# Attention steps with their projection unit whole, ahead of the turned output

**Trace summary.** How to read it: one execution, slowest core, us unless ns; L and a number is a source line. 1 busy time by engine, 2 the same in 40 slices (tenths; PEclk the granted TensorE clock), 3 DMA queues, 4 the chain that set the end, 5 groups by cost and what they waited for, 6 DMA issues and landing times.

```text
span 2154.8 us, 33803 instructions; the slowest of 8 cores (2139.0 to 2154.8 us)
## 1 busy us (share of the span) xinstructions
PE 1970.8 (91%) x14020; PEld 1171.9 (54%) x14020; DVE 790.1 (37%) x1445; ACT 435.2 (20%) x807; POOL 96.8 (4%) x175
## 2 busy tenths in 40 slices
PE   1239899998999999999989999999999999999997
PEld 1225567676656666654446666445666644566543
DVE  2353456777703112248841111332111133211178
ACT  2311122565541111104650000000000000001022
POOL 1100001000000000000000000000000000000000
PEclk9989999998999999999999999999999999999998
DMA  9996576658373585584346996325494432544522
GB/s 193 219 185 106 111 138 114 117 92 137 63 167 68 95 151 99 98 171 161 138 108 115 187 178 159 66 53 90 68 169 69 66 71 46 100 71 78 94 103 117
DMA packets 51558, 249.44 MB, mean 116 GB/s; under 512 B 10472, under 2 KB 20328, under 8 KB 23920
## 3 DMA queue, kind: packets, MB, share of 16 engines
q0 software_dynamic: 28448, 171.51, 47.4%
q1 hardware_dynamic: 22960, 75.77, 10.9%
HBM read 392.60 MB, written 30.88 MB: 197 GB/s over the span
## 4 chain that ended last, share of the span: by engine, by line
PE 78%; DMA 11%; DVE 6%; issue 2%; ACT 2%; SPq 0%; POOL 0%; DVEq 0%; ACTq 0%; POOLq 0%
PE quad L632 58%; PE quad L719 6%; DMA ring<-wa 5%; PE quad L940 4%; PE quad L852 3%; DMA xs<-xin 2%; PE quad L731 1%; DVE tW L1507 1%; PE quad L642 1%; DMA conD<-CB 1%; PE quad L782 1%; DVE XR L1629 1%; ACT mergedT L1171 1%; DMA XP<-gluD 1%; DVE tmp L1620 1%
## 5 line engine op out<-in xcount | busy, mean ns | idle before, releaser
L632 PE MATMUL quad<-mergedT,ring 128*128 128x384 bf16 x4224 | 692.2, 327 | 7.0 <-ACT mergedT L1171 6.0
L632 PEld LDWEIGHTS quad<-mergedT,ring 128*128 128x128 bf16 x4224 | 413.2, 98 | 282.7 <-issue 12.1
L632 PE MATMUL quad<-ring,hT 128*128 128x512 bf16 x1152 | 249.0, 379 | 0.0
L632 PE MATMUL quad<-uT,ring 128*128 128x384 bf16 x1344 | 223.5, 329 | 4.4 <-ACT sg L1134 4.4
L632 PEld LDWEIGHTS quad<-ring,hT 128*128 128x128 bf16 x1152 | 112.7, 98 | 135.7
L632 PEld LDWEIGHTS quad<-uT,ring 128*128 128x128 bf16 x1344 | 132.3, 98 | 93.6 <-issue 8.0
L642 PE MATMUL quad<-csT,ring 128*128 128x17 bf16 x1536 | 46.8, 173 | 124.2 <-DMA ring<-wa 64.0
L719 PE MATMUL quad<-uT,ring 128*128 128x384 bf16 (+2 forms) x864 | 149.7, 332 | 0.0
L1586 DVE TENSOR_TENSOR hT<-quad,tA 128x384 bf16<-128x384 f32 x66 | 36.8, 558 | 306.0 <-PE quad L632 299.6
L1586 DVE TENSOR_TENSOR hT<-quad,tB 128x384 bf16<-128x384 f32 x66 | 36.8, 558 | 300.1 <-PE quad L632 300.0
L1196 ACT ACTIVATE tA<-quad 128x384 f32<-128x384 f32 x66 | 32.4, 491 | 557.6 <-PE quad L632 557.6
(11 more groups left out here) (204 smaller groups left out, 1958.6 us busy)
## 6 DMA issues: line engine op xcount, KB each, us to landing
ring<-w POOLq DMA_DIRECT2D x75, 1024.0 KB, 10.6
ring<-wa POOLq DMA_DIRECT2D x48, 1024.0 KB, 17.3
ring<-wgt POOLq DMA_DIRECT2D x16, 1024.0 KB, 12.4
xs<-xin SPq DMA_DIRECT2D x10, 1024.0 KB, 14.3
XS<-xin SPq DMA_DIRECT2D x9, 1024.0 KB, 6.0
x1D<-XS SPq DMA_DIRECT2D x9, 1024.0 KB, 3.8
XR<-x1D SPq DMA_DIRECT2D x9, 1024.0 KB, 6.0
ring<-wbr POOLq DMA_DIRECT2D x8, 1024.0 KB, 9.0
```

The costliest lines, as they stand in the source:

```text
L632: ins = e.matmul(out, lhsT=lhsT, rhs=rhs, start=(i == 0), stop=(i == len(pairs) - 1))
```

**Timings so far.**

| what | value |
|---|---|
| median of 3 runs | 2157.26 us (2151.36 to 2221.32) |
| profiled execution | 2156.29 us; span of its slowest core 2154.8 us |
| TensorE matmul, busy share of the span | 91% |
| VectorE, ScalarE | 37%, 20% |
| attention stage, 394 to 594 us: TensorE, VectorE, ScalarE busy | 177.3, 149.0, 113.7 us of 200 |
| TensorE's waits there: for a weight load / a free bank read by VectorE (sample blocks) / the normalised output | 7.3 (1 time) / 4.1 (3) / 4.0 (4) us |
| granted TensorE clock, mean of the core | 0.983 |

**Computes.**

```
u = layer_norm(x) * (1 + sc1) + sh1
proj = jnp.dot(u, w_in)
q, k, v, glu_a, glu_b, gate_a, gate_b = jnp.split(proj, SPLITS, axis=-1)
...
# attend: 128-query blocks, each against its own and the previous key block
s = jnp.einsum('bnqhgd,bnkhd->bnhgqk', qb, kk, preferred_element_type=jnp.float32) * ATTN_SCALE
...
p = sink_softmax(jnp.where(valid[None, :, None, None], s, NEG), sinks)
o = jnp.einsum('bnhgqk,bnkhd->bnqhgd', p.astype(vv.dtype), vv)
...
merged = jax.nn.sigmoid(gate_a) * jnp.dot(attn, w_br_attn) + jax.nn.sigmoid(gate_b) * jnp.dot(conv, w_br_conv)
```

**Change tried.** All 16 matmuls of a step's projection unit are issued together, after the scores and ahead of `turn_o`; none is left behind it. Small pieces that some steps carry (a gate row, a conditioning column block, the statistics) stay between the unit and `turn_o`. The numbers of matmuls and the banks stay the same.

```diff
                 projs = [a for kind, *a in PIECES[n] if kind == "proj"]
                 for a in projs:
-                    proj_half(*a, range(0, 8))
+                    proj_half(*a, range(0, 16))
                 for kind, *a in PIECES[n]:
                     if kind == "row":
                         gate_row(*a, (6, 7))
...
                 if n >= 1:
                     pe.wait_ge(dve_done, ("free", ("O", n - 1)))
                     turn_o(n - 1)
-                for a in projs:
-                    proj_half(*a, range(8, 16))
```

**Effect.** Slower: a run takes 0.52% more time than it did.

The changed kernel takes 2166.28 us (median of 6 runs) against 2154.32 us for the kernel before, and the ratio of the two is 1.0052 (95% interval 1.0039 to 1.0065), about 11 us. The changed kernel took 2163.15 to 2166.4 us.

What follows compares the result with a forecast made beforehand. TensorE (91% busy) was taken to bound the kernel. Prompt steps 8.0 us plus sample steps 3 us less 0.8 us given back made about +10 us on 2156: 2166 us, between 2157 and 2175.

Steps and rivals of the forecast that it cites:

- what bounds the stage and which way it goes: Attention stage: TensorE bounds it, working 177.3 of 200 us; moving eight matmuls ahead of the output's turn makes the kernel slower.
- The 0.35 us per prompt step: Prompt steps: turn to values takes 0.90 us with nothing behind the turn, against 0.55 us beside the eight matmuls.
- the doubt that it was peculiar to the unit-free step: Strongest opposing case: extra 0.35 us is an artefact, the copy hides under transposes; about 2154 us, no separate chance given.
- 23 x 0.35 = 8.0 us: Prompt blocks: 23 steps with a unit turn one, each losing 0.35 us as values wait for the copy; 8.0 us.
- three steps, about 3 us: Sample steps: moving the half ahead delays the turn by about 1.3 us, less where VectorE was busy; about 3 us.
- what is given back: Attention stage: normalised output gets 1.3 us more cover before its turn; under 1 us gained, 0.8 us in the sum.
- that later stages only shift: Behind the attention stage: nothing else changes, units end about 0.15 us earlier and later stages shift whole.

**Why the prediction was right, with two terms mis-sized.**

**The main cause.** The half unit behind the turned output was the cover under which another engine read that output out of the PSUM bank that the next values matmuls write. With the unit whole ahead of the turn TensorE meets that readout bare, and behind the longer of the waits its clock falls as well. The attention stage grew by 12.1 us per core in the profile (4.0 us up to the turn of the probabilities of unit 31, the last prompt unit, and 8.1 us from there to the first gate matmul behind the stage), the kernel by 11 us (2166.28 us, ratio 1.0052). The bank is shown by giving the turned output one of its own in an otherwise changed kernel. 13 turned outputs of prompt blocks got a bank apart from the values (the projection units of q kept to one bank instead of two for it). Behind them the distance from one turn of the probabilities to the next went from 5.05 to 4.71 us in steps with nothing but a unit, and it stayed at 5.05 us where the bank was still shared; of the 7.6 us of waits in the sample steps 2.55 us were left when two outputs of three got other banks. That it is a fixed time is shown by putting only 3 of 16 matmuls behind the turn: 4.71 us in every prompt step with a unit. The whole kernel's time bears the cause out for the sample steps, where other banks made it 2158.14 to 2158.5 us. It doesn't for the prompt steps, where the kernel with own banks took 2164.7 to 2171.45 us, no less than with the change (2163.15 to 2166.4 us).

The Trainium skill, page "PSUM — Partial Sum Buffer", section "PSUM bank collisions raise a hardware error", asks that PSUM be guarded by bank and quadrant and not by address. By that rule two results that fill all partitions, as the prompt blocks' do, need separate banks to be free of each other, and in the kernels with separate banks the wait was gone; other columns of the same bank weren't tried.

**Right: what bounds the stage and which way it goes.** TensorE sets the pace of these steps, so work moved from under a wait costs time though nothing was added. The 0.35 us per prompt step, taken from a step that had no unit and so nothing behind its turn, was measured as 0.34 us (0.27 us in the steps that had stood at 4.78 us), so the doubt that it was peculiar to the unit-free step is out.

**Mis-sized: "23 x 0.35 = 8.0 us" in the prompt steps.** The price held and the count did not. A turned output is paid for in the step behind it. Of the 23, 17 were paid for between the units 0 and 31, 5.6 us in all, and three in the steps 31 to 33, of which 31 and 32 together grew by 0.9 us. The last three are followed by unit-free steps (4, 14 and 22), and there 0.1 us was given back each time, as the turn waited for the normalised output anyway (3.60 us before and 3.49 after in two of them). Around the loads of new weights (steps 7, 8, 16 and 23 to 25) the changed kernel is 1.1 us shorter, which looks like scatter: the profiles of all eight kernels give sums of 37.8 to 38.9 us there, and the two compared lie at the ends. Net: 4.0 us up to unit 31. That is at the low end, as the four kernels with whole prompt units and one bank take 162.2 to 163.1 us up to there and the three with at least 3 matmuls behind the turn 157.5 to 158.2 us. With whole units in the prompt steps alone the kernel took 2158.29 us, 5.6 us more by its ratio of 1.0026 (1.0006 to 1.0045).

**Mis-sized: "three steps, about 3 us" in the sample steps.** The longer waits were sized well, 3.5 us (7.6 less 4.1). What was left out is what TensorE's idleness does. Waits of 1.27 to 1.46 us ahead of the values had left the clock at 1.00; behind waits of 2.19 to 2.85 us it mostly fell, to 1.2 GHz for part of the next unit, which then took up to 5.30 us where 2.77 us is usual. With filler matmuls in the wait, which bring the values not a bit nearer, every unit was back at 2.77 us and the stretch from unit 31 to the gates lost 3.0 us of its 43.3. So the 8.1 us of that stretch are 3.5 us of wait, 3.0 us of clock, and 1.6 us that is the dearer steps 31 and 32 (0.9 us) and scatter. With whole units in the four sample steps alone the stretch was 42.7 us and the kernel took 2160.03 to 2162.57 us, against 2154.62 to 2157.85 us before.

The Trainium skill, page "TensorE: Matmul & The Clock Gate", section "What's actually happening", says that the array's clock is gated by how busy the engine has been of late, with the throttled state as the default. By that rule a wait can cost twice, once as idle time and once as slower matmuls; the trace agrees, 0.68 granted in the unit behind a 2.55 us wait. The drop is not certain for each wait: on two cores the unit behind the first long wait still took 2.77 us and only the last took 3.8 us, and on two others it was the last, behind the longest wait, that took 2.77 us.

**Right, but small: what is given back.** Less than 1 us was expected, 0.8 us in the sum. The waits for the normalised output fell from 4.0 us to 2.9 us on core 6, so by 1.1 us.

**Not borne out: that later stages only shift.** In the two profiles the part behind the stage, where the program is the same, took 1555.6 us before and 1551.4 us after (means over the cores). The four kernels with whole prompt units and one bank lie at 1551.4 to 1552.6 us there, the other four, own banks included, at 1554.0 to 1555.6 us. So some of what the prompt steps lose seems to be given back later; why stays open. The part ahead of the stage, also the same program, was 3.0 us shorter, half of it by one core. So the mean span of the cores grew by 5.0 us only, and the 12.1 us of the stage and the 11 us of the slowest core are near each other without being the same sum.

The total, +10 us forecast and +11 us measured, is thus partly the luck of errors that cancel. In the profiles the prompt steps (4.0 us, and 0.9 us in steps 31 and 32) lost 3 us less than forecast and the sample steps 4 us more; by the kernels with one part of the change each, the prompt steps cost 5.6 us instead of 8.0 us and the sample steps some 6 us instead of 3 us.

**What to carry to other kernels.**

Before work is moved from behind a short operation to ahead of it, ask who reads the operation's result and what waits for that readout; a step that already lacks the work shows the price, here to 0.01 us. A small piece left behind is enough if it is as long as the readout: 3 of 16 matmuls did in the prompt steps what 8 had done. When a change lengthens TensorE's waits, add what the clock may take from the matmuls behind them, and look at the mean duration of one matmul (334 against 327 ns over the cores here, 344 ns on the slowest), not at idle time alone.

**What the runs showed of the hardware that was not expected.**

- Work that nobody reads made the changed kernel's sample steps faster: 24 extra matmuls, 3.9 us of TensorE's time in waits, shortened the stretch from unit 31 to the gates from 43.3 to 40.3 us, and the granted clock stayed at 1.00.
- The lower clock followed waits of 2.2 to 2.9 us within steps that are otherwise busy: with 2.55 us idle ahead of it the next unit took 2.77 us on two cores and 4.04 to 5.30 us on the other six. With three matmuls left behind the turn the first such wait was 1.72 us, and the clock was low over the next unit on four cores of eight; waits of 0.90 to 1.46 us ahead of the values were never followed by it.
- A turned output of 256 columns cost 0.34 us where it had to be read out before the next write to its bank, while the ScalarE copy in it took 0.38 us (457.96 to 458.34); the first part of the copy lies under the turn of the probabilities (457.70 to 458.31).
